# Second feed-forward: where its block products begin, and when their setup is made

### What is the reference?

```python
# x: 512 tokens x 1024; D_FF = 2816; w_in: 1024 x 5632; w_out: 2816 x 1024
def swiglu(u, w_in, w_out):
    a, b = jnp.split(u @ w_in, 2, axis=-1)
    return (jax.nn.silu(a) * b) @ w_out
...
    h = h + 0.5 * gt1 * swiglu(u, w_ffn1_in[l], w_ffn1_out[l])
...
    h = h + gt2 * hybrid_mixer(u, w_in[l], ...)
    u = modulate(rms_norm(h, g_ffn2[l]), sh3, sc3)
    h = h + 0.5 * gt3 * swiglu(u, w_ffn2_in[l], w_ffn2_out[l])
```

### What does the change do?

Pair 4 becomes the first mixed pair. Its weight sums (`quad_sums`), which were pair 5's and stood in the queues beside pair 4, now stand beside pair 3, ahead of the four steps `tokens_lo`, which have kept their place. ScalarE's copies of the weight sums come ahead of its last two copies of token sums, and the order of the counted copies says so.

```diff
-MIX_0, MIX_LAST = 5, KF - 1
+MIX_0, MIX_LAST = 4, KF - 1
...
-FIRST_COPIES = ("t1", "t3", "t2", "t4", "s2", "s4")
+FIRST_COPIES = ("t1", "t3", "s2", "s4", "t2", "t4")
...
             def tokens_lo(n):
 
                 t = (0, 2, 1, 3)[n]
-                dve.wait_ge(mix_copied, n + 1)
+                dve.wait_ge(mix_copied, FIRST_COPIES.index(f"t{t + 1}") + 1)
...
-            def quad_sums(phase, i):
-
-                dve.wait_ge(hi_ready, phase + 4 * i + 3)
-                quad_lo(mix_a, slice(0, KD), raw_pair(1)[0][:, 0:KD, :]).then_inc(mix_step, 1)
+            def quad_sums(phase, i, jj):
+
+                dve.wait_ge(hi_ready, phase + 4 * i + 2 * jj + 1)
+                quad_lo(mix_a, slice(0, KD), raw_pair(jj)[0][:, 0:KD, :]).then_inc(mix_step, 1)
                 dve.wait_ge(sums_done, 2 * (KD - 1))
-                sum_3(i, 1)
-                sum_1(i, 1)
-                sum_2(i, 1)
-                sum_4(i, 1)
-                sums_lo(i, 1)
+                sum_3(i, jj)
+                sum_1(i, jj)
+                sum_2(i, jj)
+                sum_4(i, jj)
+                sums_lo(i, jj)
...
                         if mixes(f, i, jj + 1):
-                            quad_sums(phase, i)
+                            quad_sums(phase, i, jj + 1)
```

### Where does the old version spend its time?

How to read it: one execution, slowest core, us unless ns; L and a number is a source line. 1 busy time by engine, 2 the same in 40 slices (tenths; PEclk the granted TensorE clock), 3 DMA queues, 4 the chain that set the end, 5 groups by cost and what they waited for, 6 DMA issues and landing times.

```text
span 1196.6 us, 20598 instructions
## 1 busy us (share of the span) xinstructions
PE 1180.2 (99%) x7503; PEld 993.1 (83%) x7503; DVE 825.8 (69%) x1275; ACT 686.3 (57%) x1291; POOL 60.3 (5%) x98
## 2 busy tenths in 40 slices
PE   7999999999999999999999999999999999999998
PEld 5788888888888887777787878888889999998887
DVE  4566666665665694777587566666789999988552
ACT  5576676675555585676773535544446666653331
POOL 1000000000111000000402110003000000000000
PEclk9999999999999999999999999999999999999999
DMA  9777777777665233221233132653233333342440
GB/s 323 225 211 203 184 182 202 203 204 185 171 162 129 54 104 90 71 53 53 71 88 91 53 92 71 211 148 100 71 106 106 105 104 102 103 132 78 114 114 27
DMA packets 278063, 152.53 MB, mean 127 GB/s; under 512 B 8021, under 2 KB 273390, under 8 KB 277998
## 3 DMA queue, kind: packets, MB, share of 16 engines
q1 hardware_dynamic: 273898, 149.62, 45.0%
q10 hardware_dynamic: 4100, 2.02, 0.6%
HBM read 145.31 MB, written 6.29 MB: 127 GB/s over the span
## 4 chain that ended last, share of the span: by engine, by line
PE 92%; DVE 3%; ACT 2%; DMA 1%; issue 1%; SPq 0%; ACTq 0%; DVEq 0%
PE tail L2231 8%; PE tail L2235 7%; PE tail L2240 7%; PE region L2231 7%; PE region L2240 7%; PE region L2235 7%; PE tail L2221 5%; PE region L2326 5%; PE region L2322 5%; PE region L2319 5%; PE tail L2223 5%; PE tail L2222 5%; PE region L2221 2%; PE region L2223 2%; PE region L2222 2%; DMA ada_early<-in_w_ada 1%
## 5 line engine op out<-in xcount | busy, mean ns | idle before, releaser
L782 ACT ACTIVATE w_hi<-raw 128x1024 fp32r<-128x1024 f32 (+1 forms) x160 | 178.7, 1117 | 228.9 <-PE tail L2240 107.7
L1375 DVE TENSOR_TENSOR w_lo<-raw,w_hi 128x1024 fp32r<-128x1024 f32 (+1 forms) x158 | 205.8, 1302 | 70.0 <-ACT w_hi L782 68.9
L802 ACT ACTIVATE ada_raw<-ada_raw,cond 128x128 f32<-128x128 f32 x448 | 134.1, 388 | 1.4 <-DMA ada_raw<-in_w_ada 1.4
L2221 PE MATMUL tail<-u_hi,w_hi 128*128 128x512 f32 x264 | 107.7, 408 | 0.9 <-DVE w_lo L1375 0.9
L2223 PE MATMUL tail<-u_hi,w_lo 128*128 128x512 f32 x264 | 103.2, 391 | 0.0
L2222 PE MATMUL tail<-u_lo,w_hi 128*128 128x512 f32 x264 | 103.0, 390 | 0.0
L1383 DVE TENSOR_TENSOR ada_raw<-ada_raw 128x512 f32<-128x512 f32 x112 | 62.6, 559 | 52.1 <-ACT ada_raw L802 49.9
L2231 PE MATMUL region<-u_hi,w_hi 128*128 128x512 f32 x368 | 91.1, 390 | 0.1
L2240 PE MATMUL region<-u_hi,w_lo 128*128 128x512 f32 x368 | 90.9, 389 | 0.0
L2235 PE MATMUL region<-u_lo,w_hi 128*128 128x512 f32 x368 | 90.9, 389 | 0.0
L2231 PEld LDWEIGHTS region<-u_hi,w_hi 128*128 128x128 f32 x368 | 68.9, 188 | 15.1 <-issue 0.6
(11 more groups left out here) (493 smaller groups left out, 2358.9 us busy)
## 6 DMA issues: line engine op xcount, KB each, us to landing
raw<-in_w_ffn_in SPq DMA_DIRECT2D x168, 256.0 KB, 3.5
ada_raw<-in_w_ada SPq DMA_DIRECT2D x56, 512.0 KB, 4.7
raw<-in_w_in SPq DMA_DIRECT2D x90, 256.0 KB, 3.3
raw<-in_w_ffn_out SPq DMA_DIRECT2D x32, 384.0 KB, 5.2
raw<-in_w_ffn_out SPq DMA_DIRECT2D x32, 320.0 KB, 4.5
ada_early<-in_w_ada SPq DMA_DIRECT2D x8, 1024.0 KB, 10.6
gates<-kept_gates SPq DMA_DIRECT2D x16, 256.0 KB, 2.9
raw<-in_w_out SPq DMA_DIRECT2D x16, 256.0 KB, 3.2
```

The source lines that it names most:

```text
L782: act.activation(w_hi[:, slot % 2, 0:k, :], raw[:, slot, 0:k, :], ACT.Copy).then_inc(hi_ready, 1)
L802: ins = act.activation(piece[:, k, :], piece[:, k, :], ACT.Copy, scale=cond[:, k:k + 1])
L1375: dve.tensor_tensor(w_lo[:, slot % 2, 0:k, :], raw[:, slot, 0:k, :], w_hi[:, slot % 2, 0:k, :].bitcast(f32), ALU.subtract).then_inc(lo_rea ...
L2221: pe.matmul(bank(b), wh, xh, start=start and n == 0, stop=False)
```

### What were the times without the change?

| | before |
|---|---|
| median of 3 runs | 1198.19 us (1197.83 to 1199.64) |
| the profiled execution | 1198.35 us, span 1196.6 us |
| TensorE (PE) busy | 1180.2 us, 99% |
| VectorE (DVE) busy | 825.8 us, 69% |
| ScalarE (ACT) busy | 686.3 us, 57% |
| chain that ended last | PE 92%, DVE 3%, ACT 2% |
| granted TensorE clock | 9 tenths or more in every slice |

### What was expected?

The prediction took TensorE to bound the kernel: 5.4 us of wait less 0.83 us saved makes 4.6 us more, less some tenths if small gaps close, giving 1202.6 us, range 1201.2 to 1203.9.

### What happened to the run time?

Change in run time: +0.52%.

| | before | after |
|---|---|---|
| median of 6 runs | 1198.38 us (1197.43 to 1199.64) | 1204.57 us (1203.56 to 1206.55) |
| ratio, 95% interval | | 1.0052, 1.0039 to 1.0065 |
| the profiled execution's span | 1196.6 us | 1203.3 us |
| first matmul of pair 4 | 889.63 us | 889.45 us |
| first matmul of pair 5 | 900.51 us | 907.09 us |

The kernel is 6.2 us slower by the medians (4.7 to 7.8 us by the interval). Between the two traces the difference is 6.7 us, and the last two rows say where it arises: pair 4 takes 6.76 us more, and what comes behind it takes the same time.

What follows compares the result with a forecast made beforehand.

Steps and rivals of the forecast that it cites:

- What a mixed pair saves: On TensorE in pair 4: a plain pair takes 10.88 us, a mixed one 10.05 us, so 0.83 us less, all on the path.
- That VectorE's queue sets the wait, and how long: In pair 4: weight sums delay VectorE's low parts to about 898.0 us; TensorE, needing them at 892.5 us, waits about 5.4 us.
- What the wait costs: On TensorE in pair 4: about 5.4 us of standing still, added to the sum, with groups of four matmuls at 0.478 us.
- That nothing is given back later, and no second wait comes: After pair 4's wait: VectorE and TensorE stand nearly as in pair 5 before; no second wait, no lost time regained.
- What would have turned the outcome: Beside pair 3: VectorE's queue fills uncounted idle time, is through by 892.5 us, nothing waits: 1197.4 us; no separate chance given.

### Why was the prediction right on the wait and wrong on the time?

**Main cause.** The change makes TensorE, the engine that bounds the kernel, stand still in pair 4 (now mixed: 84 matmuls of 256 tokens in place of 48 of 512) until VectorE has made the low parts of the token sums, and then run nearly all of its next 24 matmuls at half clock. In pair 4 the trace shows a wait of 5.31 us and 2.29 us of slow matmuls, against 0.83 us saved. The wait is there because TensorE now needs the token sums 10.87 us earlier, where their low parts had 7.09 us to spare, and because the weight sums, now ahead of them in VectorE's queue, make them 1.47 us later. With the four low-part steps of the token sums left out (ScalarE's high copies of them put ahead, other low parts in their place in the matmuls), pair 4 took 10.05 us in place of 17.64 us and the kernel 1198.69 us, against 1198.47 us of the kernel before beside it.

**What a mixed pair saves.** The prediction put a plain pair at 10.88 us and a mixed one at 10.05 us, 0.83 us less. With the wait away the pair took 10.05 us. Right.

**That VectorE's queue sets the wait, and how long.** The prediction let the weight sums delay the low parts of the token sums by what the queue's gaps of 1.98 and 0.41 us do not take up, put the end of the last low part at about 898.0 us and the wait, from 892.5 us on, at 5.4 us; its own two figures give 5.5. The step ended at 897.6 us, in a trace in which pair 4 also began 0.18 us earlier, and the wait was 5.31 us. Right within 0.2 us. The prediction named the 7 us to spare, but told the wait as the work of the weight sums; they make 1.47 us of it, and 3.78 us come from the earlier use (10.87 us less the 7.09 us to spare). So low parts put ahead of the weight sums would by this sum still leave an estimated 3.8 us of wait; that order was not run. That the copies on ScalarE might be what is late was ruled out: with the last of them 6.87 us earlier, the idle time was 5.15 us and not 5.16.

**What the wait costs.** This step failed. The prediction added the idle time to the sum and let the matmuls behind it run at 0.478 us for four; it left out what the idle time does to the clock. The granted clock fell during the idle 5.16 us and was 0.52 behind it, 1.2 GHz, and six groups took 5.16 us in place of 2.87. That is the missing term, 2.29 us. With one block product made three times more in the gap, 36 matmuls, so that only 0.84 us of it was idle, the clock stayed at 1.00 and the pair was 2.17 us shorter, with the wait ending at the same place. With the missing term the prediction's sum is 4.6 + 2.3 = 6.9 us; the traces differ by 6.7 us and the medians by 6.2 us. Without it the forecast, 1202.6 us, was 2.0 us too low and its range ended 0.7 us below the measured 1204.57 us.

**That nothing is given back later, and no second wait comes.** From pair 5 on, the kernel took 296.21 us against 296.09 us. Right. It also works the other way: with one wait for each product, which made the gap 2.23 us, TensorE ran closer behind VectorE and lost 0.74 us behind pair 4.

**What would have turned the outcome,** that VectorE would be through by 892.5 us and nothing would wait, did not come: it was about 5 us late, without a pause in its queue from 885.37 us on.

### What carries over to other kernels?

Before a result is used earlier than it was, or work is put ahead of it in the queue of an engine that is off the critical path, take three figures: how much earlier the first use comes (10.87 us here), what the result had to spare (7.09 us), and what is put ahead of it beyond the gaps of the queue (1.47 us). What is left over lands on the bounding engine; the 69% busy share of VectorE did not tell it. Price a wait of TensorE as its idle time plus what the matmuls behind it lose at the lower clock: a gap of 5.16 us cost 2.29 us on top here, one of 2.23 us less than 0.1. And where one wait covers several steps that are used one after the other, a wait for each use can halve the gap, but it moves the consumer closer to the producer for all that follows.

### What did the runs show of the hardware?

- In the change, after 5.16 us without a matmul, and with ScalarE's copies ahead, after 5.15 us, the clock was at its lower level for about 5 us of full work (0.52 and 0.50 granted); with one wait for each product, after 2.23 us without a matmul, and with the gap filled, after 0.84 us, it stayed at 2.4 GHz. What lies between was not tried.
- At 1.2 GHz each group of four matmuls of 256 columns starts 0.855 us after the group before it, which is 4 x 256 columns at 1.2 GHz (0.853 us). At 2.4 GHz they take 0.478 us, 0.051 us more than their columns (0.427 us), some 13 ns for each matmul; eight matmuls of 512 columns take 1.81 us, 13 ns each more than theirs. So the low clock makes these matmuls 1.8 times slower and not twice, and splitting a product into smaller matmuls pays this fixed part more often. Every matmul here has a weight load of its own (7539 of each on the page of the profile); whether the 13 ns come from that was not tried. The Trainium skill, "TensorE: Matmul & The Clock Gate", section "Wait — 56ns, not 53.3ns?", has such a fixed cost, hidden at the low clock and about 2.5 ns at the high one; the trace agrees that it is hidden at the low clock, and its size here is five times that. By the page's figures a mixed pair would save an estimated 1.19 us (48 matmuls of 215.8 ns less 84 of 109.2 ns); measured was 0.83 us.
